# The FFN depthwise convolution of a two-layer ConvFFN trunk moved from TensorE to ScalarE, VectorE and GpSimd

## The chip, the cores and the metric

One Trainium2 chip, 8 cores. The batch has 8 sequences, and each core runs the same program on one of them; no core talks to another. The metric is device time in microseconds of the slowest core, as the median of several executions.

## The reference, cut to what matters

```python
D_MODEL = 1024; BATCH = 8; SEQ = 4096; DEPTH = 2
FFN_KERNEL = 3; D_FF = 2816
def conv_ffn(h, w_up, conv_f_w, w_down):
    u = jnp.einsum("bsd,df->bsf", h, w_up)          # 1024 -> 2 * 2816
    u = causal_dwconv(u, conv_f_w)                  # out[t] = sum_k w[k] u[t-2+k], per channel
    gate, val = jnp.split(u, 2, axis=-1)
    return jnp.einsum("bsf,fd->bsd", jax.nn.silu(gate) * val, w_down)
for l in range(DEPTH):
    h = rmsnorm(x, mix_norm_g[l]); x = x + token_mixer(h, ...)
    h = rmsnorm(x, ffn_norm_g[l]); x = x + conv_ffn(h, ...)
return rmsnorm(x, final_norm_g)
```

The token mixer holds two depthwise convolutions of its own, of 31 and of 3 taps, and two projections.

## The kernel before, in words

The program is one straight line, written out by Python, with four stages: mixer, FFN, mixer, FFN. A barrier over all engines stands after each. The sequence lies on chip in 8 tiles of 512 positions, channels on the 128 partitions, and each stage runs over the 8 tiles in order. Every engine works through its own queue in the order in which the code emits it. `op` (L213) makes the engine wait for whoever last wrote or read the buffers named, on the same engine too, and counts a semaphore up when the operation is done.

**Matrix work.** All matmuls are emitted by `mm` (L270), 128x128 weights against 512 columns, into one of 8 PSUM banks taken in turn (`alloc_bank`). The weights come through a ring of 5 slots: `next_unit` (L261) issues one load on SyncE's queue as soon as the slot's last reader is done.

**An FFN tile** (`ffn_tile`, L574) has 22 units, one for each 128 channels of gate and value. `up(j)` runs 8 matmuls for the gate half (bank bG) and 8 for the value half (bV). The two halves are then convolved in two ways:

- Gate: ScalarE evicts bG to a bf16 buffer (L592) and saves its last two columns for the next tile (L594); GpSimd puts the previous tile's two columns in front (L591). One unit later, in `conv(j)`, TensorE applies the three taps as 3 matmuls with diagonal 128x128 weights, which arrive in the same ring slot as the up weights (2432 columns a unit), and ScalarE applies Silu to the result (L626).
- Value: VectorE does it in fp32: first tap (L599), the other two (L602, L605) from PSUM into an SBUF accumulator, then two corrections for the first two columns (L608, L611) and the saving of the last two (L614).

GpSimd multiplies gate and value into `gbuf` (L628). From j = 2 on, one step of the next tile's norm is emitted after each unit until nine are done (18 in the last stage, where the final norm runs too): a Square on ScalarE (L421) and one matmul against a matrix of ones. Behind the 22 units come the norm's second half (`norm_p2`, L434: Sqrt on ScalarE, a reciprocal and 8 multiplications on VectorE) and the down projection: 8 output blocks of 22 matmuls, which read `gbuf[0]` to `gbuf[21]` in order, each added to x by VectorE (L648).

**Before the first stage** (`prologue_builds`, L395) the diagonal weights are built by broadcast multiplications of the identity (L357) and stored to HBM: A (31 taps) and B (3 taps) of the mixers, on VectorE and GpSimd, and F (`build_F`, L385, one call for each layer) on GpSimd. GpSimd's queue holds, in this order: A of layer 0, the loads of x tiles 3 and 4, A of layer 1, F of layer 0, B of layer 1, F of layer 1, the loads of x tiles 5 to 7, which overwrite the region that held the diagonals. Then follow the casts of the remaining weights to bf16 (`issue_casts`, L449): 22 pieces for stage 0, one at each of three points of every mixer tile (its start, behind the 31-tap convolution, behind the input projection), each behind a wait for TensorE's last matmul emitted so far.

Of the kernel before, what the change touches and what calls it, by code (L numbers as in the profile page):

```python
# [12 lines left out]
L = 2  # L13
# [126 lines left out]
def build_program():  # L140
# [11 lines left out]
    sO = dt("sO", [L * 512, 2048], BF16, kind="Internal").ap()  # L152
    sU = dt("sU", [L * NF * 128, 2816], BF16, kind="Internal").ap()
    sD = dt("sD", [L * 1024, 2816], BF16, kind="Internal").ap()
# [8 lines left out]
    with es:  # L163
# [16 lines left out]
        var_t = sb("var", [128, T], F32)  # L180
        stg = sb("stg", [128, 17408], BF16)
        ps = es.enter_context(nc.psum_tensor("ps", [128, 8, T], F32))

# [13 lines left out]
        gbuf = stg[:, o:o + NF * T].rearrange("p (j t) -> p j t", j=NF); o += NF * T  # L197
        ubufs = [stg[:, o + k * 514:o + (k + 1) * 514] for k in range(2)]; o += 2 * 514
        hal = stg[:, o:o + NF * 2].rearrange("p (j t) -> p j t", t=2); o += NF * 2
        o = (o + 1) // 2 * 2  # L200
        halv = stg[:, o:o + NF * 4].bitcast(F32).rearrange("p (j t) -> p j t", t=2); o += NF * 4
        accs = [stg[:, o + k * 2 * T:o + (k + 1) * 2 * T].bitcast(F32) for k in range(2)]; o += 4 * T
        tmpF = [stg[:, o + k * 2 * T:o + (k + 1) * 2 * T].bitcast(F32) for k in range(2)]; o += 4 * T
        assert o <= 17408, o
# [37 lines left out]
        gfb = [Buf() for _ in range(NF)]  # L242
        ubm = [Buf() for _ in range(4)]
        ubh = [Buf() for _ in range(4)]
        halb = [Buf() for _ in range(NF)]
        halvb = [Buf() for _ in range(NF)]
        accb = [Buf(), Buf()]
        constb = Buf()
# [53 lines left out]
        def cast_piece(name, l, u0, u1):  # L302
            sem = mksem(f"s_cast_{name}{l}_{u0}")
            if name == "A":
                r0, r1 = (l * 10 + u0) * 128, (l * 10 + u1) * 128
                dst, src = sA[r0:r1, :], wA[r0:r1, :]
            elif name == "O":
                r0, r1 = (l * 4 + u0) * 128, (l * 4 + u1) * 128
                dst, src = sO[r0:r1, :], wO[r0:r1, :]
            elif name == "U":  # L310
                r0, r1 = (l * NF + u0) * 128, (l * NF + u1) * 128
                dst, src = sU[r0:r1, 0:2048], wU[r0:r1, :]
            else:
                r0, r1 = (l * 8 + u0) * 128, (l * 8 + u1) * 128
                dst = sD[r0:r1, :].rearrange("r (two h) -> (r two) h", two=2)
                src = wD[r0:r1, :].rearrange("r (two h) -> (r two) h", two=2)
            POOL.h.dma_start(out=dst, in_=src).then_inc(sem.h, 16)
            for u in range(u0, u1):
                cast_tokens[(name, l, u)] = (sem, 16)
# [64 lines left out]

        def build_F(eng, l):  # L385
            acquire(eng, [constb, prmb], [rfb])
            ins = bcast_build(eng, RF, l * PL + P_CFW, 132)
            release(eng.sig(ins), eng.name, [constb, prmb], [rfb])
            sem = mksem(f"s_dgF{l}")
            s_dg[("F", l)] = sem  # L390
            r0, r1 = l * NF * 128, (l + 1) * NF * 128
            dma(POOL, sem, sU[r0:r1, 2048:2816].rearrange("(j p) n -> p j n", p=128),
                RFr.rearrange("p (j n) -> p j n", j=NF), reads=[rfb])

        def prologue_builds():  # L395
# [5 lines left out]
            build_A(POOL, 1, RFr[:, 0:16384], rfb)  # L401
            build_F(POOL, 0)
            build_B(POOL, 1)
            build_F(POOL, 1)
            for i in (5, 6, 7):
# [168 lines left out]
        def ffn_tile(l, i, steps, p2s, tail):  # L574
            dF = dg_tok("F", l)
            units = {}
            steps = list(steps)

            def up(j):
                slot, sbf = next_unit(sU[(l * NF + j) * 128:(l * NF + j + 1) * 128, 0:2432], 2432, [cast_tokens[("U", l, j)], dF])  # L580
                W = slot[:, 0:2048].rearrange("p (c n) -> p c n", c=NCH)
                bks = []
                for s_ in range(2):
                    b = alloc_bank()
                    for c in range(NCH):
                        mm(b, W[:, c, s_ * 128:(s_ + 1) * 128], hbuf[:, c, :], c == 0, c == NCH - 1, [sbf, hbc[c]], False)
                    bks.append(b)
                bG, bV = bks
                ui = j % 2
                u_ap = ubufs[ui]  # L590
                op(POOL, lambda: nc.gpsimd.tensor_copy(out=u_ap[:, 0:2], in_=hal[:, j, :]), reads=[halb[j]], writes=[ubh[ui]])  # L591
                op(ACT, lambda: nc.scalar.activation(out=u_ap[:, 2:2 + T], in_=ps[:, bG, :], func=AF.Identity),  # L592
                   reads=[pb[bG]], writes=[ubm[ui]])
                op(ACT, lambda: nc.scalar.activation(out=hal[:, j, :], in_=ps[:, bG, T - 2:T], func=AF.Identity),  # L594
                   reads=[pb[bG]], writes=[halb[j]])
                k = j % 2
                acc = accs[k]
                c0 = l * PL + P_CFW + j * 6 + 3
                op(DVE, lambda: nc.vector.tensor_scalar(out=acc[:, 0:T], in0=ps[:, bV, :], scalar1=pcol(c0 + 2), scalar2=None,  # L599
                                                        op0=ALU.mult),  # L600
                   reads=[pb[bV], prmb], writes=[accb[k]])
                op(DVE, lambda: nc.vector.scalar_tensor_tensor(out=acc[:, 1:T], in0=ps[:, bV, 0:T - 1], scalar=pcol(c0 + 1),  # L602
                                                               in1=acc[:, 1:T], op0=ALU.mult, op1=ALU.add),
                   reads=[pb[bV], accb[k], prmb], writes=[accb[k]])
                op(DVE, lambda: nc.vector.scalar_tensor_tensor(out=acc[:, 2:T], in0=ps[:, bV, 0:T - 2], scalar=pcol(c0),  # L605
                                                               in1=acc[:, 2:T], op0=ALU.mult, op1=ALU.add),
                   reads=[pb[bV], accb[k], prmb], writes=[accb[k]])
                op(DVE, lambda: nc.vector.scalar_tensor_tensor(out=acc[:, 0:2], in0=halv[:, j, 0:2], scalar=pcol(c0),  # L608
                                                               in1=acc[:, 0:2], op0=ALU.mult, op1=ALU.add),
                   reads=[halvb[j], accb[k], prmb], writes=[accb[k]])  # L610
                op(DVE, lambda: nc.vector.scalar_tensor_tensor(out=acc[:, 0:1], in0=halv[:, j, 1:2], scalar=pcol(c0 + 1),  # L611
                                                               in1=acc[:, 0:1], op0=ALU.mult, op1=ALU.add),
                   reads=[halvb[j], accb[k], prmb], writes=[accb[k]])
                op(DVE, lambda: nc.vector.tensor_copy(out=halv[:, j, :], in_=ps[:, bV, T - 2:T]),  # L614
                   reads=[pb[bV]], writes=[halvb[j]])
                units[j] = (slot, sbf, ui, k)

            def conv(j):
                slot, sbf, ui, k = units.pop(j)
                b = alloc_bank()  # L620
                for kt in range(3):
                    m0 = 2048 + kt * 128
                    mm(b, slot[:, m0:m0 + 128], ubufs[ui][:, kt:kt + T], kt == 0, kt == 2,
                       [sbf, ubm[ui], ubh[ui]], False)
                k2 = next_tmp()
                op(ACT, lambda: nc.scalar.activation(out=tmpF[k2][:], in_=ps[:, b, :], func=AF.Silu),  # L626
                   reads=[pb[b]], writes=[tmpb[k2]])
                op(POOL, lambda: nc.gpsimd.tensor_tensor(out=gbuf[:, j, :], in0=accs[k][:], in1=tmpF[k2][:], op=ALU.mult),  # L628
                   reads=[accb[k], tmpb[k2]], writes=[gfb[j]])

            for j in range(NF + 1):
                if j < NF:
                    up(j)
                if j >= 1:
                    conv(j - 1)
                if steps and j >= 2:
                    steps.pop(0)()
            while steps:
                steps.pop(0)()
# [41 lines left out]
        for si, (kind, l, gcol) in enumerate(stages):  # L681
            if kind == "M":
                op(DVE, lambda: nc.vector.memset(a_in[:, :, 0:30], 0.0), writes=ainb)
                op(DVE, lambda: nc.vector.memset(cx[:, :, 0:2], 0.0), writes=cxb)
            else:
                op(DVE, lambda: nc.vector.memset(hal, 0.0), writes=halb)
                op(DVE, lambda: nc.vector.memset(halv, 0.0), writes=halvb)  # L687
            for i in range(NT):
# [50 lines left out]
```

How the kernel before makes its waits and increments, by code:

```python
    def wait(self, tok):  # L99
        if tok is None:
            return
        sem, val = tok
        if self.seen.get(sem.name, 0) >= val:
            return
        self.h.wait_ge(sem.h, val)
        self.seen[sem.name] = val
# [1 line left out]
    def sig(self, ins):  # L108
        self.n += 1
        ins.then_inc(self.sem.h, 1)
        return (self.sem, self.n)
# [107 lines left out]
        def dma(q, sem, out, in_, reads=(), writes=(), extra=()):  # L219
            acquire(q, reads, writes)
            for t in extra:
                q.wait(t)
            q.h.dma_start(out=out, in_=in_).then_inc(sem.h, 16)
            sem.total += 16
            tok = (sem, sem.total)
            release(tok, "dma:" + sem.name, reads, writes)
            return tok
# [74 lines left out]
        def cast_piece(name, l, u0, u1):  # L302
# [4 lines left out]
            elif name == "O":  # L307
                r0, r1 = (l * 4 + u0) * 128, (l * 4 + u1) * 128
                dst, src = sO[r0:r1, :], wO[r0:r1, :]
            elif name == "U":
                r0, r1 = (l * NF + u0) * 128, (l * NF + u1) * 128
                dst, src = sU[r0:r1, 0:2048], wU[r0:r1, :]
            else:
                r0, r1 = (l * 8 + u0) * 128, (l * 8 + u1) * 128
                dst = sD[r0:r1, :].rearrange("r (two h) -> (r two) h", two=2)
                src = wD[r0:r1, :].rearrange("r (two h) -> (r two) h", two=2)
            POOL.h.dma_start(out=dst, in_=src).then_inc(sem.h, 16)
            for u in range(u0, u1):
                cast_tokens[(name, l, u)] = (sem, 16)
```

## Time and profile before

| | us |
|---|---|
| median of 3 runs | 3690.79 |
| profiled execution, span of its slowest core (core 1) | 3683.8 |
| spans of the 8 cores | 3662.6 to 3683.8 |
| TensorE busy, slowest core | 3449.2 (94%) |
| VectorE busy | 1872.0 (51%) |
| ScalarE busy | 1043.6 (28%) |
| GpSimd busy | 626.8 (17%) |

The page gives the profiled execution by its span, from the first to the last instruction; the median of the runs is 7.0 us above it. Matmul ends are modelled, so TensorE's row counts time with matmuls under way. An instruction's row shows when it began, how long it took, and in brackets how long its engine sat idle before it and whose work ended that.

### The profile page before, as it was taken

The numbers are of one execution on the slowest core, as the hardware profiler recorded it, in microseconds if no ns is written. First come the engines' busy times: TensorE is split into PE (matmuls) and PEld (weight loads), VectorE is DVE, ScalarE is ACT, GpSimd is POOL, SyncE is SP. The second block draws the span as 40 slices with busy tenths as digits, with TensorE's granted clock in tenths as the row PEclk, the third lists the DMA queues.
The fourth block names the chain that finished last, engine by engine and source line by source line (L and its number), as shares of the span: only waits on it lengthen the run. The fifth ranks groups of instructions, "written<-read, shape, count | busy, mean of one in ns | idle before, by whom it ended". The sixth has DMA issues, their size and how long they took to land.

```text
span 3683.8 us, 52643 instructions; the slowest of 8 cores (3662.6 to 3683.8 us)
## 1 busy us (share of the span) xinstructions
PE 3449.2 (94%) x15712; PEld 1534.9 (42%) x15712; DVE 1872.0 (51%) x3110; ACT 1043.6 (28%) x1943; POOL 626.8 (17%) x778
## 2 busy tenths in 40 slices
PE   0888699998999999999999999999999999999997
PEld 0333234443444444444444444444444444444443
DVE  1353233336575566557543333343657566666664
ACT  0322123333232223223213333333323322322321
POOL 2360000001132122123110000000222212211311
PEclk9989999999999999999999999999999999999998
DMA  9859977663454454444446667644444555455454
GB/s 157 267 191 232 180 173 185 179 176 129 155 158 140 153 161 138 151 157 155 140 154 176 176 176 181 175 142 141 130 152 158 162 169 179 140 172 174 156 162 136
DMA packets 148206, 606.76 MB, mean 165 GB/s; under 512 B 14656, under 2 KB 14784, under 8 KB 146976
## 3 DMA queue, kind: packets, MB, share of 16 engines
q1 hardware_dynamic: 130720, 519.49, 44.9%
q0 software_dynamic: 14096, 77.60, 11.2%
q10 hardware_dynamic: 3120, 6.29, 0.7%
q8 instruction: 142, 2.33, 0.3%
q14 instruction: 128, 1.05, 0.1%
HBM read 618.00 MB, written 83.89 MB: 191 GB/s over the span
## 4 chain that ended last, share of the span: by engine, by line
PE 82%; DMA 4%; issue 4%; DVE 4%; ACT 3%; ACTq 2%; another core or an unknown queue 0%; DVEq 0%; SPq 0%
PE ps L270 82%; ACTq L223 2%; DMA ring<-sA 2%; DMA ring<-sCA 2%; ACT stg L475 1%; DVE stg L535 1%; DVE stg L533 1%; DVE stg L481 1%; DVE hbuf L441 0%; ACT stg L537 0%; ACT L527 0%; DVE ps L439 0%; ACT stg L488 0%; DVE xs L571 0%; ACT sd L527 0%
## 5 line engine op out<-in xcount | busy, mean ns | idle before, releaser
L270 PE MATMUL ps<-hbuf,ring 128*128 128x512 bf16 x8192 | 1857.5, 382 | 90.8 <-DVE stg L481 39.4
L270 PE MATMUL ps<-stg,ring 128*128 128x512 bf16 x7072 | 1626.1, 381 | 29.0 <-DMA ring<-sCA 11.5
L270 PEld LDWEIGHTS ps<-hbuf,ring 128*128 128x128 bf16 x8192 | 800.2, 98 | 1087.4 <-issue 151.9
L270 PEld LDWEIGHTS ps<-stg,ring 128*128 128x128 bf16 x7072 | 691.0, 98 | 882.9 <-issue 80.9
L628 POOL TENSOR_TENSOR stg<-stg 128x512 bf16<-128x512 f32 x352 | 446.9, 1269 | 1542.0 <-ACT stg L626 1093.1
L592 ACT ACTIVATE stg<-ps 128x512 bf16<-128x512 f32 x352 | 210.3, 598 | 876.7 <-PE ps L270 876.7
L599 DVE TENSOR_SCALAR stg<-ps,prm_sb 128x512 f32<-128x512 f32 x352 | 264.1, 750 | 311.6 <-PE ps L270 309.8
L626 ACT ACTIVATE stg<-ps 128x512 f32<-128x512 f32 x352 | 210.2, 597 | 525.1 <-PE ps L270 524.1
L481 DVE SCALAR_TENSOR_TENSOR stg<-ps,prm_sb,stg 128x512 bf16<-128x512 f32 x128 | 94.9, 741 | 399.4 <-ACT stg L475 393.1
L602 DVE SCALAR_TENSOR_TENSOR stg<-ps,prm_sb,stg 128x511 f32<-128x511 f32 x352 | 263.8, 749 | 37.4 <-DVE stg L599 0.9
L605 DVE SCALAR_TENSOR_TENSOR stg<-ps,prm_sb,stg 128x510 f32<-128x510 f32 x352 | 263.4, 748 | 38.1 <-DVE stg L602 1.8
L513 DVE COPY stg<-stg 128x120 bf16<-128x120 bf16 x14 | 35.6, 2540 | 392.7 <-PE ps L270 392.7
L648 DVE TENSOR_TENSOR xs<-ps,xs 128x512 f32<-128x512 f32 x128 | 88.3, 690 | 288.6 <-PE ps L270 284.7
L421 ACT ACTIVATE sqb<-xs 128x512 bf16<-128x512 f32 x320 | 195.6, 624 | 95.6 <-PE ps L270 58.2
L270 PE MATMUL ps<-sqb,ones 128*128 128x512 bf16 x320 | 123.1, 386 | 96.7 <-ACT sqb L421 96.4
L439 DVE RECIPROCAL ps<-sd 128x512 f32<-128x512 f32 x40 | 134.4, 3359 | 85.8 <-ACT sd L437 85.8
L441 DVE SCALAR_TENSOR_TENSOR hbuf<-xs,prm_sb,ps 128x512 bf16<-128x512 f32 x256 | 171.4, 741 | 3.4
L475 ACT ACTIVATE stg<-ps,prm_sb 128x512 f32<-128x512 f32 x128 | 87.1, 680 | 202.5 <-PE ps L270 202.3
L591 POOL COPY stg<-stg 128x2 bf16<-128x2 bf16 x352 | 63.7, 184 | 358.5 <-DVE stg L687 358.5
L506 ACT ACTIVATE stg<-ps,prm_sb 128x512 bf16<-128x512 f32 x64 | 44.0, 687 | 269.0 <-PE ps L270 269.0
L611 DVE SCALAR_TENSOR_TENSOR stg<-stg,prm_sb 128x1 f32<-128x1 f32 x352 | 89.8, 255 | 38.0 <-DVE stg L608 2.1
L357 POOL TENSOR_TENSOR xs<-ident_sb,prm_sb 128x3968 bf16<-128x3968 f32 (+2 forms) x9 | 100.6, 11177 | 39.4 <-DMA sCA<-xs 21.1
(48 smaller groups left out, 960.6 us busy)
## 6 DMA issues: line engine op xcount, KB each, us to landing
ring<-sU SPq DMA_DIRECT2D x352, 608.0 KB, 4.0
ring<-sD SPq DMA_DIRECT2D x128, 704.0 KB, 4.5
ring<-sA SPq DMA_DIRECT2D x160, 512.0 KB, 5.0
ring<-sCA SPq DMA_DIRECT2D x128, 512.0 KB, 4.2
ring<-sO SPq DMA_DIRECT2D x64, 512.0 KB, 4.0
sU<-wU POOLq DMA_DIRECT2D x22, 1024.0 KB, 12.4
outT<-xs SPq DMA_DIRECT2D x8, 2048.0 KB, 7.7
sD<-wD POOLq DMA_DIRECT2D x8, 1408.0 KB, 14.0
```

The source lines that it names most:

```text
L270: ins = nc.tensor.matmul(ps[:, b, :], lhsT=lhsT, rhs=rhs, start=start, stop=stop)
L421: op(ACT, lambda: nc.scalar.activation(out=sqb_t[:, q, :], in_=x_i[:, k, :], func=AF.Square), reads=[xb[i]], writes=[sqbb[q]])
L439: op(DVE, lambda: nc.vector.reciprocal(out=ps[:, b, :], in_=sd_t[:]), reads=[sdb], writes=[pb[b]])
L441: op(DVE, lambda: nc.vector.scalar_tensor_tensor(out=out_fn(c), in0=x_i[:, c, :], scalar=pcol(gcol + c), in1=ps[:, b, :], op0=ALU.mult, op ...
L475: op(ACT, lambda: nc.scalar.activation(out=tmpM[k][:], in_=ps[:, bB, :], func=fn, bias=pcol(c0 + 1), scale=1.0), reads=[pb[bB], constb, pr ...
L481: op(DVE, lambda: nc.vector.scalar_tensor_tensor(out=dst, in0=ps[:, bA, :], scalar=pcol(c0), in1=tmpM[k][:], op0=ALU.add, op1=ALU.mult), r ...
L592: op(ACT, lambda: nc.scalar.activation(out=u_ap[:, 2:2 + T], in_=ps[:, bG, :], func=AF.Identity), reads=[pb[bG]], writes=[ubm[ui]])
L599: op(DVE, lambda: nc.vector.tensor_scalar(out=acc[:, 0:T], in0=ps[:, bV, :], scalar1=pcol(c0 + 2), scalar2=None, op0=ALU.mult), reads=[pb[ ...
L602: op(DVE, lambda: nc.vector.scalar_tensor_tensor(out=acc[:, 1:T], in0=ps[:, bV, 0:T - 1], scalar=pcol(c0 + 1), in1=acc[:, 1:T], op0=ALU.mu ...
L605: op(DVE, lambda: nc.vector.scalar_tensor_tensor(out=acc[:, 2:T], in0=ps[:, bV, 0:T - 2], scalar=pcol(c0), in1=acc[:, 2:T], op0=ALU.mult, ...
L626: op(ACT, lambda: nc.scalar.activation(out=tmpF[k2][:], in_=ps[:, b, :], func=AF.Silu), reads=[pb[b]], writes=[tmpb[k2]])
L628: op(POOL, lambda: nc.gpsimd.tensor_tensor(out=gbuf[:, j, :], in0=accs[k][:], in1=tmpF[k2][:], op=ALU.mult), reads=[accb[k], tmpb[k2]], wr ...
```

## The change

Both halves of each unit are convolved in the same way, from their PSUM banks, in fp32. ScalarE writes the third-tap product into an SBUF accumulator (an activation Copy with the tap as its scale) and saves the last two columns; VectorE adds the other two taps with two operations; GpSimd adds the contribution of the previous tile's columns to the first two columns of both halves with one small addition, from a table `fix` that four small operations compute for all 44 channel blocks at the start of each tile but the first. Silu is applied in place and emitted between the gate half and the value half of the next unit. There are three accumulators where there were two. The diagonal matrices F, their builds, their two stores and their part of each ring load are gone; `hal` and `fix` lie in a buffer that only the mixer's layer norm uses otherwise.

```diff
-    sU = dt("sU", [L * NF * 128, 2816], BF16, kind="Internal").ap()
+    sU = dt("sU", [L * NF * 128, 2048], BF16, kind="Internal").ap()
...
-            build_F(POOL, 0)
             build_B(POOL, 1)
-            build_F(POOL, 1)
...
+            if i > 0:
+                def edge(out, tap, col):
+                    return nc.gpsimd.tensor_tensor(out=out, in0=taps[:, :, tap], in1=hal[:, :, col], op=ALU.mult)
+                op(POOL, lambda: edge(fix[:, :, 1], 1, 1), reads=[prmb] + halb, writes=[fixb])
+                op(POOL, lambda: edge(fix[:, :, 0], 0, 0), reads=[prmb] + halb, writes=[fixb])
+                op(POOL, lambda: nc.gpsimd.tensor_tensor(out=fix[:, :, 0], in0=fix[:, :, 0], in1=fix[:, :, 1], op=ALU.add),
+                   reads=[fixb], writes=[fixb])
+                op(POOL, lambda: edge(fix[:, :, 1], 0, 1), reads=[prmb] + halb, writes=[fixb])
+
+            def gate(j):
+                k = j % 3
+                acc, (ag, av) = accs[k], accb[k]
+                op(ACT, lambda: nc.scalar.activation(out=acc[:, 0, :], in_=acc[:, 0, :], func=AF.Silu),
+                   reads=[ag], writes=[ag])
+                op(POOL, lambda: nc.gpsimd.tensor_tensor(out=gbuf[:, j, :], in0=acc[:, 0, :], in1=acc[:, 1, :], op=ALU.mult),
+                   reads=[ag, av], writes=[gfb[j]])
...
                 for s_ in range(2):
                     b = alloc_bank()
                     for c in range(NCH):
                         mm(b, W[:, c, s_ * 128:(s_ + 1) * 128], hbuf[:, c, :], c == 0, c == NCH - 1, [sbf, hbc[c]], False)
...
+                    n, a, ab = 2 * j + s_, acc[:, s_, :], accb[k][s_]
+                    c0 = l * PL + P_CFW + 3 * n
+                    op(ACT, lambda: nc.scalar.activation(out=a, in_=ps[:, b, :], func=AF.Copy, scale=pcol(c0 + 2)),
+                       reads=[pb[b], prmb], writes=[ab])
+                    if i + 1 < NT:
+                        op(ACT, lambda: nc.scalar.activation(out=hal[:, n, :], in_=ps[:, b, T - 2:T], func=AF.Copy),
+                           reads=[pb[b]], writes=[halb[n]])
+                    op(DVE, lambda: nc.vector.scalar_tensor_tensor(out=a[:, 1:T], in0=ps[:, b, 0:T - 1], scalar=pcol(c0 + 1),
+                                                                   in1=a[:, 1:T], op0=ALU.mult, op1=ALU.add),
+                       reads=[pb[b], ab, prmb, halb[n]], writes=[ab])
+                    op(DVE, lambda: nc.vector.scalar_tensor_tensor(out=a[:, 2:T], in0=ps[:, b, 0:T - 2], scalar=pcol(c0),
+                                                                   in1=a[:, 2:T], op0=ALU.mult, op1=ALU.add),
+                       reads=[pb[b], ab, prmb], writes=[ab])
+                    if s_ == 0 and j >= 1:
+                        gate(j - 1)
+                if i > 0:
+                    op(POOL, lambda: nc.gpsimd.tensor_tensor(out=acc[:, :, 0:2], in0=acc[:, :, 0:2], in1=fix[:, 2 * j:2 * j + 2, :], op=ALU.add),
+                       reads=accb[k] + [fixb], writes=accb[k])
-            def conv(j):
...
-                for kt in range(3):
-                    m0 = 2048 + kt * 128
-                    mm(b, slot[:, m0:m0 + 128], ubufs[ui][:, kt:kt + T], kt == 0, kt == 2,
-                       [sbf, ubm[ui], ubh[ui]], False)
```

## Rows read from the trace of the kernel before

**Rows 1.** The page: its head, and busy time of TensorE.

```profile
span 3683.8 us, 52643 instructions; the slowest of 8 cores (3662.6 to 3683.8 us)
PE 3449.2 (94%) x15712; PEld 1534.9 (42%) x15712; DVE 1872.0 (51%) x3110; ACT 1043.6 (28%) x1943; POOL 626.8 (17%) x778
```

**Rows 2.** The chain that ended last, in order of time: start, length, what.

```profile
108.05 49.76 PE ps L270 x213
...
245.93 18.37 issue
...
870.76 1041.27 PE ps L270 x4816
...
1917.18 50.09 PE ps L270 x220
...
2604.61 1054.14 PE ps L270 x4864
```

**Rows 3.** Stretches: length; busy PE, PEld, DVE, ACT, POOL; clock, DMA share, GB/s.

```profile
870.00:1913.00 1043.00, 1041.25 (x4816) 471.06 (x4816) 622.13 (x1194) 282.25 (x616) 245.56 (x350) 1.00 0.47 150
330.00:460.00 130.00, 91.25 (x363) 36.49 (x361) 32.08 (x40) 27.85 (x40) 1.66 (x3) 0.91 0.99 178
```

**Rows 4.** Groups of instructions by line and form: busy time, mean ns, idle before.

```profile
L628 POOL TENSOR_TENSOR stg<-stg 128x512 bf16<-128x512 f32 x352 | 446.9, 1269 | 1542.0 <-ACT stg L626 1093.1 <-DVE stg L605 413.0 <-DVE stg L602 22.3
L592 ACT ACTIVATE stg<-ps 128x512 bf16<-128x512 f32 x352 | 210.3, 598 | 876.7 <-PE ps L270 876.7
L475 ACT ACTIVATE stg<-ps,prm_sb 128x512 f32<-128x512 f32 x128 | 87.1, 680 | 202.5 <-PE ps L270 202.3
L626 ACT ACT_TABLE_LOAD x16 | 20.5, 1283 | 27.3 <-PE ps L270 27.3
```

**Rows 5.** Two lines of VectorE alone: ns min/median/max.

```profile
L602 DVE SCALAR_TENSOR_TENSOR stg<-ps,prm_sb,stg x352: 749/749/752, 876.8 to 3619.6; 128x511 f32<-128x511 f32 x176
...
L608 DVE SCALAR_TENSOR_TENSOR stg<-stg,prm_sb x352: 220/220/1217, 878.9 to 3621.3; 128x2 f32<-128x2 f32 x176
```

**Rows 6.** Timeline of one FFN unit: start, length, instruction.

```profile
1403.21 0.18 POOL L591 COPY stg<-stg 128x2 bf16<-128x2 bf16 x1
...
1403.48 0.17 ACT L594 ACTIVATE stg<-ps 128x2 bf16<-128x2 f32 x1 [1.21 <-POOL stg L591]
...
1403.96 0.60 ACT L626 ACTIVATE stg<-ps 128x512 f32<-128x512 f32 x1 [0.30 <-PE ps L270]
...
1404.45 0.62 ACT L421 ACTIVATE sqb<-xs 128x512 bf16<-128x512 f32 x1
...
1407.49 0.75 DVE L599 TENSOR_SCALAR stg<-ps,prm_sb 128x512 f32<-128x512 f32 x1 [0.57 <-PE ps L270]
...
1408.34 0.75 DVE L602 SCALAR_TENSOR_TENSOR stg<-ps,prm_sb,stg 128x511 f32<-128x511 f32 x1
```

**Rows 7.** Timeline of the end of a tile's units.

```profile
1484.93 1.28 ACT L437 ACT_TABLE_LOAD   x1
...
1485.94 0.22 DVE L611 SCALAR_TENSOR_TENSOR stg<-stg,prm_sb 128x1 f32<-128x1 f32 x1
1486.23 0.69 ACT L437 ACTIVATE sd<-ps,epsc 128x512 f32<-128x512 f32 x1
...
1486.36 1.27 POOL L628 TENSOR_TENSOR stg<-stg 128x512 bf16<-128x512 f32 x1 [0.68 <-DVE stg L611]
```

**Rows 8.** Timeline of GpSimd and of VectorE in the first mixer stage.

```profile
183.31 28.45 POOL L357 TENSOR_TENSOR xs<-ident_sb,prm_sb 128x16896 bf16<-128x16896 f32 x1 [21.10 <-DMA sCA<-xs]
...
235.90 28.44 POOL L357 TENSOR_TENSOR xs<-ident_sb,prm_sb 128x16896 bf16<-128x16896 f32 x1 [18.22 <-DMA sU<-xs]
...
286.18 0.89 POOL L223 DMA_DIRECT2D xs<-xT  x1 [19.91 <-DMA sU<-xs]
...
318.12 3.89 POOL L317 DMA_DIRECT2D sU<-wU  x7
...
239.30 25.09 DVE L513 COPY stg<-stg 128x120 bf16<-128x120 bf16 x1 [26.91 <-PE ps L270]
```

More of the change, by code:

```diff
@@ L181, in build_program @@
         stg = sb("stg", [128, 17408], BF16)
+        hal = var_t[:, 0:4 * NF].rearrange("p (n t) -> p n t", t=2)
+        fix = var_t[:, 4 * NF:8 * NF].rearrange("p (n t) -> p n t", t=2)
         ps = es.enter_context(nc.psum_tensor("ps", [128, 8, T], F32))
@@ L197, in build_program @@
         gbuf = stg[:, o:o + NF * T].rearrange("p (j t) -> p j t", j=NF); o += NF * T
[L198 to L203, printed above, removed]
+        accs = [stg[:, o + k * 4 * T:o + (k + 1) * 4 * T].bitcast(F32).rearrange("p (s t) -> p s t", s=2) for k in range(3)]; o += 12 * T
         assert o <= 17408, o
@@ L242, in build_program @@
         gfb = [Buf() for _ in range(NF)]
[L243 to L247, printed above, removed]
+        halb = [Buf() for _ in range(2 * NF)]
+        fixb = Buf()
+        accb = [[Buf(), Buf()] for _ in range(3)]
         constb = Buf()
@@ L311, in cast_piece @@
                 r0, r1 = (l * NF + u0) * 128, (l * NF + u1) * 128
-                dst, src = sU[r0:r1, 0:2048], wU[r0:r1, :]
+                dst, src = sU[r0:r1, :], wU[r0:r1, :]
             else:
@@ L383, in build_B @@
             dma(POOL, sem, sCB[l * 128:(l + 1) * 128, :], RBr, reads=[rbb])
[L385 to L393, printed above, removed]
         def prologue_builds():
@@ L574, in ffn_tile @@
         def ffn_tile(l, i, steps, p2s, tail):
-            dF = dg_tok("F", l)
-            units = {}
             steps = list(steps)
+            taps = prm[:, l * PL + P_CFW:l * PL + P_CFW + 6 * NF].rearrange("p (n k) -> p n k", k=3)
+            if i > 0:
[13 more added lines that the diff above has]
+                   reads=[ag, av], writes=[gfb[j]])
             def up(j):
-                slot, sbf = next_unit(sU[(l * NF + j) * 128:(l * NF + j + 1) * 128, 0:2432], 2432, [cast_tokens[("U", l, j)], dF])
+                slot, sbf = next_unit(sU[(l * NF + j) * 128:(l * NF + j + 1) * 128, :], 2048, [cast_tokens[("U", l, j)]])
                 W = slot[:, 0:2048].rearrange("p (c n) -> p c n", c=NCH)
-                bks = []
+                k = j % 3
+                acc = accs[k]
                 for s_ in range(2):
@@ L586, in up @@
                         mm(b, W[:, c, s_ * 128:(s_ + 1) * 128], hbuf[:, c, :], c == 0, c == NCH - 1, [sbf, hbc[c]], False)
[L587 to L613, printed above, removed]
@@ L614, in up @@
-                op(DVE, lambda: nc.vector.tensor_copy(out=halv[:, j, :], in_=ps[:, bV, T - 2:T]),
-                   reads=[pb[bV]], writes=[halvb[j]])
-                units[j] = (slot, sbf, ui, k)
-            def conv(j):
-                slot, sbf, ui, k = units.pop(j)
-                b = alloc_bank()
-                for kt in range(3):
-                    m0 = 2048 + kt * 128
-                    mm(b, slot[:, m0:m0 + 128], ubufs[ui][:, kt:kt + T], kt == 0, kt == 2,
-                       [sbf, ubm[ui], ubh[ui]], False)
[L625 to L635, printed above, removed]
+                    n, a, ab = 2 * j + s_, acc[:, s_, :], accb[k][s_]
[5 more added lines that the diff above has]
+                           reads=[pb[b]], writes=[halb[n]])
@@ L636, in ffn_tile @@
+                    if s_ == 0 and j >= 1:
[3 more added lines that the diff above has]
+                       reads=accb[k] + [fixb], writes=accb[k])
+            for j in range(NF):
+                up(j)
                 if steps and j >= 2:
                     steps.pop(0)()
+            gate(NF - 1)
             while steps:
@@ L684, in build_program @@
                 op(DVE, lambda: nc.vector.memset(cx[:, :, 0:2], 0.0), writes=cxb)
-            else:
-                op(DVE, lambda: nc.vector.memset(hal, 0.0), writes=halb)
-                op(DVE, lambda: nc.vector.memset(halv, 0.0), writes=halvb)
             for i in range(NT):
```

## The prediction

> **What bounds the kernel now.** I read the page's head first: TensorE is busy 94% of 3683.8 us [rows 1], so the question is whether that is work or waiting. The chain of waits, in order of time, answers it: each FFN stage is one unbroken piece of matmuls, 4816 in 1041.27 us and then 4864 in 1054.14 us [rows 2]. That is 1041.27 / 4816 = 0.2162 us for a matmul, with the granted clock at 1.00, the 2.4 GHz level [rows 3]. Nothing else ends last in an FFN stage: of 1043 us VectorE works 622, ScalarE 282 and GpSimd 246, and the DMA engines are busy 0.47 [rows 3]. The first mixer stage is different. From its first matmul to that of the FFN it takes 870.76 - 108.05 = 762.7 us; the second mixer, with the same matmuls, takes 2604.61 - 1917.18 = 687.4 [rows 2]. So the first loses 75 us to something of its own, and the timeline shows two causes. A small VectorE copy at 239.30 lasts 25.09 us and ends at 264.4, exactly when GpSimd's second build of F ends (235.90 + 28.44) [rows 8]; 18.37 us of it stand in the chain as time in which nothing else is late [rows 2]. And from 330 to 460 us the DMA engines are busy 0.99, the weights come late, and only 363 matmuls (78.5 us) are done in 130 us: 51 us lost [rows 3]. That stretch follows seven weight casts issued at once at 318.12 [rows 8], due long before but queued on GpSimd behind the builds.
>
> **What the change takes from TensorE.** The 3 diagonal matmuls of each of 22 units: 66 a tile, 1056 in 16 tiles, at 0.2162 us = 228.3 us. As the FFN stages are one chain of matmuls, all of it leaves the path if the other engines follow at the new pace. A unit is now 16 matmuls, 3.46 us, or 17 with a norm matmul, 3.68 us.
>
> **Throughput of the others in a unit.** VectorE: four operations of 0.749 us [rows 5] in place of three and three small ones: 3.0 us. A dependent pair starts 0.85 us apart (1407.49 to 1408.34) [rows 6]; the pairs of the two halves are independent of each other, so about 3.1 to 3.4 us. ScalarE: two Copies from PSUM with a per-partition scale, which the trace does not show. Their bounds are 0.598 (eviction without such an operand) and 0.680 (with a bias operand) [rows 4]; I take 0.68, two savings of 0.17 [rows 6], a Silu of 0.60 and at times a Square of 0.62 [rows 6]: 2.3 to 2.9 us, and independent ones overlap (starts 0.49 apart, 1403.96 to 1404.45) [rows 6]. GpSimd: 1.27 [rows 4] and the fix. All stay under 3.46; VectorE is nearest.
>
> The fix (2x2 columns) has no row: it lies between the 2-column copy, 0.18 [rows 6], and the full product, 1.27 [rows 4]. I take 0.20, by the nearest row. The Trainium skill ("GPSIMD Engine Reference", section 3.1) gives 2.6 cycles an element for a two-input operation, by which the arithmetic of four elements would be an estimated 9 ns beside the dispatch; the sum by it would be the same.
>
> **The new loop.** The order of emission closes a loop from unit to unit. The last value operation of unit j-1 on VectorE releases the fix on GpSimd, that releases Silu(j-1), and behind Silu on ScalarE's queue stand the value Copy of unit j and its saving, for which VectorE's next value pair waits. Its length: handover VectorE to GpSimd 0.20 (1486.16 to 1486.36) [rows 7], fix 0.20, handover to ScalarE 0.09 (1403.39 to 1403.48) [rows 6], Silu to the next start 0.49, Copy and saving, which overlap, 0.75, handover 0.10 (estimated as the last), value pair 0.85 + 0.75. Sum 3.43 us against 3.46 for TensorE: level, with next to no reserve. With the fix and the saving at their dear ends (1.27, and Copy plus saving without overlap 0.85) it would be 4.6. At 3.43 TensorE sets the pace; each unit without a norm matmul (13 of 22, 4 in the last stage) that costs the loop 0.1 more leaves it 0.1 behind. The banks hide such a lag within a tile: a unit takes two banks of 7 or 8 where it took three.
>
> **The end of a tile.** What the lag costs falls due there. Before, the last convolution left room. Now, counted from TensorE's last up matmul: handover 0.10, Copy and saving 0.75, handover 0.10, pair 1.60, handover 0.20, fix 0.20, handover 0.09, Silu 0.60, handover 0.10, product 1.27, handover 0.10: 5.11 us until the last block of `gbuf` stands. The down projection's 22nd matmul wants it after 21 x 0.2162 = 4.54. So TensorE waits 0.57 in each tile, and 0.25 for lag: 0.8 x 16 = 13 us (8 if there is no lag, some 60 if the loop is 0.25 us longer).
>
> **Edits at nothing.** The four small GpSimd operations at the head of a tile read columns saved in the tile before, and GpSimd has been idle since that tile's last product, through a down projection of 176 matmuls, 38 us; even at 1.27 each they are done. No cast is queued with them, as those belong to the mixer stages. The norm's second half comes some 2 us later on VectorE, under the same 38 us. Ring loads shrink by 16% and the stage by about 11%, so the DMA share of 0.47 stays. SyncE's queue keeps its order. The Silu table still loads once a tile.
>
> **The first mixer stage.** Without F, GpSimd skips both builds and both waits for their stores: the loads of x tiles 5 to 7 wait only for the store at 183.31 and start 103 us earlier (286.18 - 183.31) [rows 8]. The VectorE copy meets no build: 18 us back. The casts reach the head of the queue at about 318 - 103 = 215 us; by then four pieces are due and not seven. If the burst's cost goes by its number, 51 x 4/7 = 29 us stay and 22 are won. I take 40 in all; the bounds are 15 (the copy's stall alone, some of it overlapped) and 75 (this stage as fast as the second mixer).
>
> **Sum.** -228.3 + 13 - 40 = -255. On the profiled span 3683.8 - 255 = 3428; with the 7.0 us by which the median of the runs lies above it, 3435.
>
> **Rivals.**
> (a) The loop sets the pace. For it: 3.43 and 3.46 are level, and fix and Copy are estimates. Against: both taken by the nearest row. At 3.8 us a unit, a tile of the first FFN stage loses 13 x 0.34 + 9 x 0.12 = 5.5 us and one of the last 4 x 0.34 + 18 x 0.12 = 3.5: 72 us in all, so 3435 - 4 (the lag already counted) + 72 = 3503.
> (b) The first mixer wins only the stall, as casts and x loads now meet earlier and saturate the DMA engines all the same: 3435 + 25 = 3460.
> (c) Slower: Copy and Silu need different tables, and ScalarE reloads at each change, twice a unit. A load takes 1.283 us [rows 4] and the next activation starts 1.30 after it (1484.93 to 1486.23) [rows 7]. Both loads lie in the loop: 3.43 + 2.60 = 6.03 a unit, against 3.55 on average: 2.48 x 352 = 873 more, so 3435 - 13 + 873 = 4295. It decides from about 4.3 us a unit, where the loop eats 255 us. Against it: Identity and Square evict under Silu's table with no load of their own; Silu's line loads 16 times in 16 tiles [rows 4]. The Trainium skill ("ScalarE: Activation LUTs", section "Table sets") says that copy is in every set, which speaks against (c); its section "What ACT_TABLE_LOAD costs" gives 2.66 us for a switch, by which (c) would be near 5250. No run here shows a Copy yet; for the price the trace disagrees, with 1.30.
>
> **How the numbers follow.** Forecast 0.62; (a) 0.16; (b) 0.16; (c) 0.04; 0.02 for what I have not seen. The forecast's own range, from no lag and 75 us won to 15 won, is 3395 to 3460; taking in (a) gives 3390 to 3505. A difference under about 2% (74 us) could not be told from no change; all but (c) and part of the unseen lie beyond it: faster 0.94, within 2% 0.02, slower 0.04.
>
> **What would show it.** FFN stages of about 1041 - 114 + 6 = 933 us with matmuls still one chain; a TensorE wait for GpSimd's product (0.5 to 1.5 us) once a tile at the 22nd down matmul; the value Copy at 0.6 to 0.7 us; no table load beyond one a tile before Silu; no 25 us copy in the first mixer, seven casts no longer together, and this stage at about 720 us. Wrong if units run at over 3.55 us with TensorE waiting for banks, or if 330 to 460 us stays as starved as it was.

## The result and the profile after

The changed kernel takes 3458.36 us (median of 4 runs, 3449.66 to 3468.1). Its ratio to the kernel before is 0.9367, 95% interval 0.934 to 0.9395: 6.3% faster, where 3435 us, 6.9%, was forecast. Executions in which the cores of a die ran longer at a lower granted clock are left out of every ratio and time here. The profiled execution took 3455.39 us, 1.0 us more than its span.

The stages, each the mean over the 8 cores. A stage is counted from its first activation (that of the mixer's gate, that of the FFN's first unit) to that of the next stage; the second mixer and the last FFN end with the start of their last addition to x. "Start" is the time until the first activation.

```
us                            start  mixer 1   FFN 1  mixer 2   FFN 2
before                        112.2    755.3  1050.2    674.2  1059.4
before, profiled once more    111.9    762.2  1050.2    673.1  1057.2
after                         117.7    721.9   945.1    673.9   951.0
after, profiled once more     117.4    727.1   944.6    674.7   951.4
```

So the FFN stages give 105.1 + 108.4 = 213.5 us, the first mixer 33, and the start takes 5.5 back. The mean span falls by 241 us, that of the slowest core by 229. The difference lies in the first mixer: the core that ends last now takes 737.5 us for it (core 4; all cores 711 to 738), 15.6 above the mean, and before it took 760.8 (core 1; all cores 739 to 765), 5.5 above the mean.

The page's head after the change, and its line of busy times, to be set beside [rows 1]:

```profile
span 3454.4 us, 50351 instructions; the slowest of 8 cores (3418.8 to 3454.4 us)
PE 3214.7 (93%) x14656; PEld 1428.2 (41%) x14656; DVE 1873.8 (54%) x2402; ACT 1311.4 (38%) x2559; POOL 599.5 (17%) x786
```

1056 matmuls are gone, VectorE is as busy as before with 708 fewer instructions, and ScalarE has taken 268 us more. The FFN stage by stretch (columns as in [rows 3]):

```profile
849.80:1787.60 937.80, 930.89 (x4288) 419.15 (x4288) 634.39 (x842) 413.59 (x924) 262.54 (x358) 1.00 0.45 148
```

4288 matmuls x 0.2162 = 927.1 of 937.8 us: TensorE still sets the pace at the 2.4 GHz level. The groups of the new operations, which answer to [rows 4]:

```profile
L589 ACT ACTIVATE stg<-ps,prm_sb 128x512 f32<-128x512 f32 x704 | 480.4, 684 | 785.7 <-PE ps L265 772.4 <-DVE stg L594 1.8 <-issue 0.5
L573 ACT ACTIVATE stg<-stg 128x512 f32<-128x512 f32 x352 | 221.9, 630 | 178.2 <-POOL stg L603 171.1 <-DVE stg L597 0.7
L603 POOL TENSOR_TENSOR stg<-stg,var 128x4 f32<-128x4 f32 x308 | 61.5, 200 | 864.8 <-DVE stg L597 864.8
L573 ACT ACT_TABLE_LOAD x16 | 20.5, 1283 | 7.0 <-POOL stg L603 7.0
```

The Copy with a scale (L589) takes 0.684 us, the fix (L603) 0.200, and the idle time column shows the loop: Silu (L573) waits for the fix, the fix for VectorE's last operation (L597). The Copy has no table load of its own, and Silu loads 16 times in 16 tiles. That is what the Trainium skill says ("ScalarE: Activation LUTs", section "Table sets"): copy is in every set; the trace agrees.

The end of a tile's units in the timeline, to be set beside [rows 7]:

```profile
1513.47 4.70 PE L265 MATMUL ps<-stg,ring 128*128 128x512 bf16 x21
...
1516.33 0.20 POOL L603 TENSOR_TENSOR stg<-stg,var 128x4 f32<-128x4 f32 x1 [1.04 <-DVE stg L597]
1516.63 0.63 ACT L573 ACTIVATE stg<-stg 128x512 f32<-128x512 f32 x1 [2.15 <-POOL stg L603]
...
1517.46 1.26 POOL L575 TENSOR_TENSOR stg<-stg 128x512 bf16<-128x512 f32 x1 [0.93 <-ACT stg L573]
...
1518.87 2.33 PE L265 MATMUL ps<-stg,ring 128*128 128x512 bf16 x9 [0.70 <-POOL stg L575]
```

The down projection does 21 matmuls and waits 0.70 us for the last product: the new wait, where the prediction put it. GpSimd's timeline in the first mixer, on the slowest core, and a piece of the chain there (start, length, what):

```profile
190.69 0.90 POOL L220 DMA_DIRECT2D xs<-xT  x1 [23.41 <-DMA sCB<-xs]
...
223.94 2.03 POOL L312 DMA_DIRECT2D sU<-wU  x4
239.70 0.50 POOL L312 DMA_DIRECT2D sU<-wU  x1 [13.73 <-PE ps L265]
```
```profile
229.31 34.40 DMA ring<-sA
```

TensorE's timeline there:

```profile
263.95 5.78 PE L265 MATMUL ps<-hbuf,ring 128*128 128x512 bf16 x16 [17.96 <-DMA ring<-sA]
290.33 16.60 PE L265 MATMUL ps<-hbuf,ring 128*128 128x512 bf16 x64 [20.60 <-DMA ring<-sA]
```

The loads of x come 95 us earlier than in [rows 8], and four casts follow, not seven; a fifth goes out at 239.70, 16 us later. But then one weight load of the ring is in the chain for 34.4 us, and TensorE waits twice, 17.96 and 20.60 us, for such loads. The six loads of `sA` issued from 200 to 300 us land after 50.9 us (median), where the median of all of them is 5.1. From 240 to 300 us TensorE does little, and at a lower clock:

```profile
240.00:300.00 60.00, 20.13 (x70) 7.55 (x68) 8.77 (x9) 7.46 (x10) 0.20 (x1) 0.66 0.86 136
```

70 matmuls are 15.1 us at 0.2162; this core loses 45 of 60 us here. The granted clock is 0.66, so part of the stretch is at the 1.2 GHz level.

### The profile page after: what moved, and what is told of

The parts are those of the page before. It is cut to its first block, busy times and chain, and to the rows that moved or that the text cites. A ratio compares the mean times of both kernels' runs of the same rounds, so it can differ in the third digit from the quotient of the medians.

```text
span 3454.4 us, 50351 instructions; the slowest of 8 cores (3418.8 to 3454.4 us)
## 1 busy us (share of the span) xinstructions
PE 3214.7 (93%) x14656; PEld 1428.2 (41%) x14656; DVE 1873.8 (54%) x2402; ACT 1311.4 (38%) x2559; POOL 599.5 (17%) x786
## 4 chain that ended last, share of the span: by engine, by line
PE 74%; DVE 8%; ACT 6%; issue 5%; DMA 3%; ACTq 3%; another core or an unknown queue 1%; POOL 1%; DVEq 0%; POOLq 0%; SPq 0%
PE ps L265 74%; DMA ring<-sA 3%; ACTq L220 3%; DVE stg L594 2%; DVE stg L597 2%; ACT stg L589 1%; ACT stg L573 1%; ACT stg L458 1%; DVE stg L518 1%; DVE stg L516 1%; ACT L420 1%; DVE stg L464 1%; POOL stg L603 0%; ACT L510 0%
## 5 line engine op out<-in xcount | busy, mean ns | idle before, releaser
L265 PE MATMUL ps<-hbuf,ring 128*128 128x512 bf16 x8192 | 1837.5, 383 | 105.4 <-DMA ring<-sA 57.4
L265 PE MATMUL ps<-stg,ring 128*128 128x512 bf16 x6016 | 1336.0, 379 | 16.8 <-POOL stg L575 10.8
L265 PEld LDWEIGHTS ps<-stg,ring 128*128 128x128 bf16 x6016 | 583.4, 97 | 740.3 <-issue 44.5
L589 ACT ACTIVATE stg<-ps,prm_sb 128x512 f32<-128x512 f32 x704 | 480.4, 684 | 785.7 <-PE ps L265 772.4
L594 DVE SCALAR_TENSOR_TENSOR stg<-ps,prm_sb,stg 128x511 f32<-128x511 f32 x704 | 526.7, 748 | 176.7 <-ACT var L592 141.9
L597 DVE SCALAR_TENSOR_TENSOR stg<-ps,prm_sb,stg 128x510 f32<-128x510 f32 x704 | 526.4, 748 | 75.1 <-DVE stg L594 2.3
L573 ACT ACTIVATE stg<-stg 128x512 f32<-128x512 f32 x352 | 221.9, 630 | 178.2 <-POOL stg L603 171.1
L496 DVE COPY stg<-stg 128x120 bf16<-128x120 bf16 x14 | 10.4, 744 | 376.1 <-PE ps L265 376.1
L603 POOL TENSOR_TENSOR stg<-stg,var 128x4 f32<-128x4 f32 x308 | 61.5, 200 | 864.8 <-DVE stg L597 864.8
L458 ACT ACTIVATE stg<-ps,prm_sb 128x512 f32<-128x512 f32 x128 | 87.0, 680 | 236.6 <-PE ps L265 236.4
L592 ACT ACTIVATE var<-ps 128x2 f32<-128x2 f32 x616 | 101.2, 164 | 0.0
```

The costliest lines, as they stand in the source:

```text
L265: ins = nc.tensor.matmul(ps[:, b, :], lhsT=lhsT, rhs=rhs, start=start, stop=stop)
L458: op(ACT, lambda: nc.scalar.activation(out=tmpM[k][:], in_=ps[:, bB, :], func=fn, bias=pcol(c0 + 1), scale=1.0), reads=[pb[bB], constb, pr ...
L573: op(ACT, lambda: nc.scalar.activation(out=acc[:, 0, :], in_=acc[:, 0, :], func=AF.Silu), reads=[ag], writes=[ag])
L589: op(ACT, lambda: nc.scalar.activation(out=a, in_=ps[:, b, :], func=AF.Copy, scale=pcol(c0 + 2)), reads=[pb[b], prmb], writes=[ab])
L594: op(DVE, lambda: nc.vector.scalar_tensor_tensor(out=a[:, 1:T], in0=ps[:, b, 0:T - 1], scalar=pcol(c0 + 1), in1=a[:, 1:T], op0=ALU.mult, o ...
L597: op(DVE, lambda: nc.vector.scalar_tensor_tensor(out=a[:, 2:T], in0=ps[:, b, 0:T - 2], scalar=pcol(c0), in1=a[:, 2:T], op0=ALU.mult, op1=A ...
```

## The experiments

**The builds of F put back, with and without their stores.** The first kernel puts both on GpSimd's queue again, the second the builds alone.

```diff
             build_A(POOL, 1, RFr[:, 0:16384], rfb)
+            build_F(POOL, 0)
             build_B(POOL, 1)
+            build_F(POOL, 1)
```

> The changed kernel with the two builds of F and their two stores put back on GpSimd's queue (into an array that nothing reads). Theory 1 (the forecast's): the first mixer stage gained because GpSimd's queue was free earlier, so all of it goes: over the cores the stage took 755 us before (first gate activation to the first FFN activation) and 722 after the change, and it should be 745 to 760 again; the median rises from 3458 to about 3485 to 3495. Theory 2 (F's bytes on the DMA engines): the same here, the next run tells them apart. Rival: the gain came from the smaller ring loads or the layout of the arrays in HBM, which are as after the change: the stage stays near 722 and the median near 3458. FFN stages unchanged at 945 and 951 us for all.

> The changed kernel with the two builds of F put back and not their stores. Theory 1 (GpSimd's queue): the small VectorE copy meets a build of 28 us again or the casts come late again; the first mixer rises by 10 to 30 us above 722, the median to 3468 to 3488. Theory 2 (F's bytes): builds alone cost nothing, stage 722 and median 3458 within 5 us.

Ratios 0.9457 (0.9434 to 0.9479) and 0.9415 (0.939 to 0.944), beside 0.9367; first mixers 762.9 and 747.8 us on average, one profile each. The second ratio's interval touches that of the changed kernel (0.934 to 0.9395), but the stage is apart from it: five profiles of kernels that leave the first mixer as it is after the change give 719 to 727. So the queue's time is a cause, as theory 1 has it: builds alone bring back 21 to 26 us. The stores add some 15 more; whether by their bytes or by the waits for them on the queue, no run tells. The copy on VectorE tells more (timelines of the slowest core, first of the kernel with both, then of that with builds alone, with its casts):

```profile
241.55 25.55 DVE L508 COPY stg<-stg 128x120 bf16<-128x120 bf16 x1 [26.91 <-PE ps L266]
```
```profile
242.27 1.91 DVE L504 COPY stg<-stg 128x120 bf16<-128x120 bf16 x1 [26.91 <-PE ps L266]
```
```profile
270.76 3.01 POOL L313 DMA_DIRECT2D sU<-wU  x6
```

In the second kernel the copy lasts 1.9 to 8.5 us, according to the core, and the first mixer is 21 to 26 us longer: most of it comes from the six casts that go out together. Behind them TensorE waits 18.89, 24.77 and 9.46 us for ring loads on this core. The first kernel shows the stall by itself: on cores 1, 4 and 5 the copy meets a build and lasts 24.5 to 25.6 us, on the five others it starts 1.4 to 2.2 us before the build and lasts 0.19 to 0.20. Those three take 767.8 us for the stage on average, the five others 760.0, though they issue eight casts at once and not seven; the two groups overlap. Before the change only core 2 escapes the stall: 738.6 us, eight casts, against 757.7 of the others. So the stall costs some 8 to 19 us more than an eighth cast.

**The casts moved out of the way.** Those of stage 0 begin six points (two tiles) later; the seven that only the second mixer needs go to the starts of the FFN tiles.

```diff
-        pieces0 = pieces_of("U", 0, NF) + pieces_of("D", 0, 8) + pieces_of("A", 1, 10) + pieces_of("O", 1, 4)
+        pieces0 = [None] * 6 + pieces_of("U", 0, NF) + pieces_of("D", 0, 8)
+        late = pieces_of("A", 1, 10) + pieces_of("O", 1, 4)
...
+        for tl, q in enumerate(late):
+            cast_sched[(1, tl, 0)] = [q]
```

> The changed kernel with the weight casts of stage 0 moved six points (two mixer tiles) later, so that none is issued beside the loads of x tiles 5 to 7; the 7 pieces that only the second mixer needs move to the starts of the first FFN stage's tiles. Theory 1: what the first mixer still loses against the second (722 against 674 us) comes from the four or five casts that are issued at once behind the loads of x; without them the weights come in time and the stage takes 680 to 700 us; median 3415 to 3435. Rival: the loads of x and the store of the diagonals saturate the DMA engines by themselves; stage 710 to 722 us, median 3445 to 3460.

3415.3 and 3416.2 us in two runs (no interval); the first mixer takes 686.9 us, as theory 1 has it, and its cores agree (682 to 693). The same stretch as above:

```profile
240.00:300.00 60.00, 58.17 (x267) 25.45 (x265) 31.95 (x40) 20.64 (x29) 0.53 (x1) 1.00 0.54 157
```

267 matmuls instead of 70, at the full clock, with the loads of x where they were (185.77 to 217.39 us). The next cast comes at 283.67, and each goes out by itself. Outside this stretch the two kernels are alike up to 780 us: in each, one stretch of 60 us falls to 219 matmuls and the others hold 258 to 280. So what was left of the first mixer's loss on the slowest core was the casts in one burst. The edit also takes seven casts out of the whole stage; no run separates that from the later start, but the loss that went lies at the burst. The Trainium skill ("DMA: Bandwidth & Descriptors", section "Queues, rings and completion order") says that a DMA engine takes its queues in turn, packet by packet. The late ring loads fit with that, though no run shows the packets' order.

**The loop made longer.** Two more additions of zero behind each fix, which the next Silu has to wait for.

```diff
+                    for _ in range(2):
+                        op(POOL, lambda: nc.gpsimd.tensor_tensor(out=acc[:, :, 0:2], in0=acc[:, :, 0:2], in1=zero, op=ALU.add),
+                           reads=accb[k] + [zerob], writes=accb[k])
```

> The changed kernel with two more additions of zero to the first two columns of each unit on GpSimd, behind the fix, in the tiles that have one. Theory 1: the loop VectorE, GpSimd, ScalarE, VectorE was 3.42 us against 3.45 for TensorE and is now 0.45 to 0.5 longer, about 3.9; it sets the pace: 13 units of a tile in the first FFN stage lose 0.45 and 9 lose 0.23, 8 us a tile; in the last 4 lose 0.45 and 18 lose 0.23, 6 us a tile; 7 tiles each, 98 us in all: median 3540 to 3570, with TensorE's wait at the end of each tile's units some 6 to 8 us longer. Rival: the loop does not matter, since TensorE runs on into free banks and the down projection: at most 0.5 us a tile more, median 3458 to 3468.

Ratio 0.9937 (0.9917 to 0.9957): nearly all of the gain is gone. The FFN stages take 1057.7 and 1053.4 us, 215 more, over twice what theory 1 said (98); its rival is dead. Two units in the timeline:

```profile
1425.79 0.20 POOL L607 TENSOR_TENSOR stg<-stg,var 128x4 f32<-128x4 f32 x1 [1.02 <-DVE stg L601]
1426.13 0.54 POOL L610 TENSOR_TENSOR stg<-stg,zero 128x4 f32<-128x4 f32 x2
...
1429.89 0.20 POOL L607 TENSOR_TENSOR stg<-stg,var 128x4 f32<-128x4 f32 x1 [1.01 <-DVE stg L601]
```

A unit takes 1429.89 - 1425.79 = 4.10 us, not 3.9: a small GpSimd operation that waits for the one before it adds 0.34 (1425.79 to 1426.13) and not 0.20. With 4.10 the sum of theory 1 gives 14 x 0.64 + 8 x 0.42 = 12.3 us for a tile of the first FFN stage and 10.6 for one of the last, 160 us for 7 tiles each. (The nine steps of a norm hold eight matmuls, as 4816 = 8 x (22 x 19 + 8 + 176) shows, so 14 units of a tile are without one and not 13, and 6 in the last stage and not 4.) Here is how one tile pays (TensorE's own timeline, and the stretch that holds it):

```profile
1462.20 0.58 PE L268 MATMUL ps<-stg,ring 128*128 128x512 bf16 x1 [3.02 <-POOL stg L579]
1466.30 0.59 PE L268 MATMUL ps<-stg,ring 128*128 128x512 bf16 x1 [3.52 <-POOL stg L579]
1470.40 35.90 PE L268 MATMUL ps<-stg,ring 128*128 128x512 bf16 x155 [3.51 <-POOL stg L579]
```
```profile
1460.00:1480.00 20.00, 10.77 (x36) 4.02 (x37) 13.75 (x17) 5.73 (x11) 6.12 (x13) 0.66 0.15 47
```

From the last norm matmul on, TensorE runs through the up matmuls at its own pace while the lag piles up in the banks, and then waits for the last three products, 3.02 + 3.52 + 3.51 = 10 us. The granted clock in this stretch is 0.66, and the 155 matmuls behind take 35.90 us, where those behind the wait after the change take 33.84. The units up to the last norm matmul take 43.8 us (1373.00 to 1416.82), against 39.7 after the change (1435.77 to 1475.48). So the 16 us a tile are 4 in those units, 10 at the three waits and 2 behind them, most of these at the lower clock (0.60 for the first 16 matmuls, then 1.00).

**The tail taken away.** 21 matmuls of the first down block, 21 of the second, then the 22nd of both.

```diff
+                    for fc in range(NF - 1):
+                        mm(b, slot[:, fc * 128:(fc + 1) * 128], gbuf[:, fc, :], fc == 0, False, [sbf, gfb[fc]], fc == NF - 2)
+                    b0, slot0, sbf0 = first[0]
+                    fc = NF - 1
+                    mm(b0, slot0[:, fc * 128:(fc + 1) * 128], gbuf[:, fc, :], False, True, [sbf0, gfb[fc]], False)
```

> The changed kernel with the down projection's first two blocks interleaved: 21 matmuls of block 0, 21 of block 1, and only then the 22nd of each, so the last product of the tile has 4.5 us more. Theory 1: the wait of 0.70 us a tile for that product is the last thing that the new chain of work costs TensorE; it goes, 16 x 0.7 = 11 us: median 3445 to 3450 and FFN stages of 939 and 945 us. Rival: the wait moves (to the next block, to VectorE's later additions or to the next tile's start), and the median stays at 3455 to 3460.

Ratio 0.9306 (0.9284 to 0.9329); FFN stages 936.0 and 942.9 us, 17 us less together and more than the 11 of theory 1. TensorE's list of waits no longer holds the product at all. The wait was 0.70 us a tile and its removal gives 1.07. The rows above show why: 21 matmuls from 1513.47 would let the next begin at 1518.01, it begins at 1518.87, and the 9 from there take 2.33 us, 0.22 more than a row of 9 would by the others (8 x 0.2162 + 0.38, the length of the last): 0.86 + 0.22 = 1.08.

**The start.** All casts behind the first two wait for x tile 0.

```diff
             cast_piece("A", 0, a, a + 2)
+            if a == 2:
+                POOL.wait((s_x[0], 16))
```

> The changed kernel with the casts behind the first two issued only when x tile 0 has landed. Theory 1: what sets the start (first gate activation at 118 us) is x tile 0 waiting behind casts on the DMA engines: it starts at 60 to 90 us, and the median falls by 10 to 40 us. Rival: the casts that were put off are needed within the first tile, and the stage loses what the start gains: median 3450 to 3465.

By the stages the rival holds: the first activation comes at 63.9 us in place of 117.7, and the first mixer takes 772.7 in place of 721.9. The ratio is 0.9342 (0.9326 to 0.9358), against 0.9376 (0.9338 to 0.9413) for the changed kernel beside it. The median, 3445.3 us, lies below the rival's range and just inside that of theory 1, but the intervals overlap.

> The changed kernel once more, for the spread of its first mixer stage and of its start over the cores. Both theories: median 3450 to 3470; FFN stages 945 and 951 us. If the later start (first gate activation at 118 us on average after the change, 112 before) belongs to the change it is seen again at 116 to 120; if it is scatter of the first transfers it may be anywhere from 110 to 120.

That repetition is the table's fourth row; it brings the later start back. So do all variants that leave the start alone, 117.5 to 118.5 us, that with the builds and stores of F put back among them. One guess was the arrays' places in HBM; the rows of `sU` were spaced as before:

```diff
-    sU = dt("sU", [L * NF * 128, 2048], BF16, kind="Internal").ap()
+    sU = dt("sU", [L * NF * 128, 2816], BF16, kind="Internal").ap()
```

> The changed kernel with the rows of the cast up weights 2816 columns apart in HBM again, as before the change, and 2048 of them loaded. Theory 1: the later start (first gate activation at 117 to 118 us over the cores in the changed kernel, with the builds of F or without, 112 before) comes from the arrays' places in HBM, which this puts back: start at 110 to 114, median 3450 to 3458. Rival: the place of the arrays has nothing to do with it: start at 115 to 120, median 3455 to 3465. FFN stages 945 and 951 us either way.

Start 118.5 us, ratio 0.9344 (0.9317 to 0.9371): not that.

> The kernel before once more, profiled. If the start (first gate activation at 112 us over the cores) belongs to it, it is seen again at 110 to 114, and the 5 us by which all changed kernels start later are a cost of the change that no run here explains. If it is scatter of the first transfers, it lies at 116 to 119 as in the others. First mixer 745 to 765 us, FFN stages 1050 and 1059 us.

The kernel before starts at 111.9 us again (the table's second row). So 5.5 us are a cost of the change whose cause stays open.

**The best version.** The later casts and the interleaved tail, with the earlier start and without it.

> The interleaved first two down blocks, the later casts and the first casts behind x tile 0, all in the changed kernel. If the three causes are separate, the gains add: 11 + 30 + 20 us, median 3385 to 3415. If the start and the casts are one limit (DMA in the first 300 us), the sum is smaller than the parts: 3415 to 3440.

> The later casts and the interleaved first two down blocks, without the earlier start. Theory 1: start and first mixer are one DMA limit (earlier start: 118 to 64 us, first mixer 51 us longer), so leaving the start as it was costs nothing: first mixer 685 to 690 us, FFN stages 937 and 942, median 3395 to 3403, as with all three. Rival: the earlier start does win some of it in combination: median 3405 to 3420.

3399.32 us (3395.43 to 3400.31), ratio 0.9217 (0.9201 to 0.9233), with all three; 3406.4 us, ratio 0.9237 (0.9188 to 0.9287), without the start. The second time lies in its rival's range and not in that of theory 1, but the intervals overlap, so no gain from the start is shown. Of its 55 us (63.3 against 117.9) 52 are lost again in the first mixer (740.7 against 688.9 us). Casts and tail do add up: that the first kernel's time lies where the sum of all three was put does not make the start a gain. Both beat both kernels.

## Why the prediction was right or wrong, point by point

- *TensorE bounds the FFN stages, and the diagonal matmuls leave the path.* Right: forecast -228.3 + 13 = -215, measured -213.5.
- *The loop is level with TensorE, 3.43 against 3.46.* Right: it runs at 3.41 us where TensorE lets it (the fix at 1499.24 and 1502.65 in the trace). The fix (0.20) and the Copy (0.68) have the values taken. "Next to no reserve" is shown by the longer loop: 0.7 us more in it costs 215 us. Rival (a) did not come, and its way of pricing is too low: it gives 160 us for that loop, as it leaves out the fall of TensorE's clock, some 2 us a tile, and part of the waits at a tile's end. Its 13 units without a norm matmul are 14.
- *The tail, 0.57 us and 0.25 for lag.* Right in place and kind: 0.70 of wait; 1.07 in all.
- *The first mixer, 40 us won.* This is the term that was mis-sized. On the core that ends last, the one that the sum is for, the stage falls from 760.8 to 737.5 us: 23 won, and 20 in the repetitions (767.0 to 747.3). The step that failed is "if the burst's cost goes by its number, 51 x 4/7 = 29 us stay". With no burst the stage takes 687 us; on that core 51 us stay, of which TensorE waits 17.96 and 20.60 us for ring loads behind four casts and a fifth. That the burst is the cause is shown by the later casts, and that the queue's time makes it by the builds put back; no run varies the number of casts alone. The 18 us for the stall of the copy are not contradicted: cores with it take 8 to 19 more than cores without it, which have one cast more. Over the cores 33 us are won (35 in the repetitions, 762 to 727) and the stage takes 722 us, as the prediction's "about 720 us". This is in part luck: the core that it started from was 5.5 above the mean of the 8, and the 722 is a mean and not the time of the core that ends last. The time comes out near rival (b), 3460, and on that core its reason is seen from 240 to 300 us: casts and x loads meet earlier, and the weights come late all the same.
- *The start* was not in the sum: +5.5 us on average, cause open.
- *The slowest core.* The sum goes from one profiled core to another. From core 1 before to core 4 after, the start costs 2.6 us, the first mixer gives 23.3, the FFN stages 104.2 and 108.5, and the second mixer costs 3.8: -229, where -255 was forecast. So 17 of the 26 us are the first mixer, and the FFN stages, the start and the second mixer are about 3 to 4 each. Over the executions counted here the slowest core lies 18 us above the mean of the 8 after the change and 11 before it. The 7.0 us added to reach the median are no fixed cost: a profiled execution lies 1.0 us above its span, so that of before was some 6 us quicker than its median.
- *No table reloads.* Right, rival (c) is out.

## What to carry to other kernels

When work is moved off a saturated TensorE, add up the chain that now leads from one unit to the next over the other engines, handovers included: its length against TensorE's time for a unit decides, not the busy shares, and most of what it lags is paid at once where TensorE next needs the last results. Work that an engine's queue no longer does also moves everything behind it: look at what that lets loose at the same moment. Transfers that it lets loose in a burst can hold up the loads that the busiest engine waits for: here 33 us were won on average and 35 stayed, until the casts were spread out. And forecast the core that ends last, not one core or the mean: the burst did not hit them alike.

## What the runs showed of the hardware that was not expected

- TensorE's granted clock falls in stretches where it waits: 0.66 from 240 to 300 us while weights are late, 0.66 from 1460 to 1480 us in the kernel with the longer loop, with waits of 3.0 to 3.5 us, against 1.00 in FFN stages with a wait of 0.70 us a tile.
- A 2x2-column addition on GpSimd is 0.20 us in its row, but each further one that waits for the one before adds 0.34.
- A wait of 0.70 us a tile on TensorE gave 1.07 us a tile when it was taken away.
- A VectorE copy of 128x120 bf16 lasts 0.19 to 0.20 us when it starts before GpSimd's 28.45 us build and 24.5 to 25.6 when it meets it, in the same kernel on different cores.
